# One order of blocks for each engine, in place of one order for all, in a hybrid decoder layer

### What does this kernel compute?

```python
h = layer_norm(x, ln_in_g, ln_in_b)
z = h @ w_in[l]                                   # 1024 -> 1536
y_s5  = s5_mixer(z[..., :512], ...)               # 32 groups of a 64-dim complex diagonal state, gelu, GLU
y_lru = rglru_mixer(z[..., 512:1024], z[..., 1024:], ...)   # conv of width 4, gates, linear recurrence, gelu gate
y = concatenate([rms_norm(y_s5), rms_norm(y_lru)])
h = layer_norm(ALPHA * h + y @ w_mix_out[l], ln1_g[l], ln1_b[l])
mem_n = layer_norm(mem, mem_ln_g[l], mem_ln_b[l])
ca = memory_cross_attention(h, mem_n, w_q[l], w_k[l], w_v[l], w_o[l])   # 4 heads of 256
h = layer_norm(ALPHA * h + ca, ln2_g[l], ln2_b[l])
ff = jnp.square(jax.nn.relu(h @ w_ff1[l])) @ w_ff2[l]                   # 1024 -> 4096 -> 1024
h = layer_norm(ALPHA * h + ff, ln3_g[l], ln3_b[l])
```

### Which lines change?

`ORDER` becomes a dictionary with one list for each of the five engines. A strand yields only where the engine in question has work, and most steps are cut to one block: one output block of a projection (before: two), one transpose group of the setup (before: eight), two slices of an affine (before: four). Weight loads (w) and the writing back of copies (k) become strands of their own on GpSimd and SyncE, placed in their lists, and the hooks go. The lists are also new as orders: for example TensorE's list has all 18 setup steps of transposes and lags ahead of the first projection.

```diff
-ORDER = ("""
-f f s s f f f f f f f s f s f m s s f s s f s s f s f s f s s s f s s s s f f f f s s m f f f f m f f m f f m f m m f
...
-""").split()
+ORDER = {
+    "PE": (
+        "fssssssssssssssssssfffffmffffffsssffsssssssssfffmmmmmmmmmmmmmmmmmffmfmfmfmmmfmfffmfmfmfmmmmmmmfmmmmxmxmxmxmxmx"
...
+    "ACT": (
+        "ffsssfsssssssssssssssssffffffffsmmffsfsmsmffffffffssssssssssssmmmmfmmmmmmmmmffmfmfmmfmmffmfmfmmfffmmfmmmmmffmf"
...
+    "DVE": (
+        "fssfssffffssmsmmmmsffffffffffffmffmfmfmmmmmmmmmmmffmffmffmmmffmmffmmffmmfmffmfmfmmxmmfmxmxmmxmmfmxmxxxfxxffxxx"
...
+    "POOL": (
+        "wwwwsmwfwwwwwwfwwwfwwwwwwwwfwwwwwwwwffffffffffff"
+    ),
+    "SP": (
+        "kkksfxskmmkmfmkfmwmwmwwmwfwxwwwkkkwwkwwkkkwkkkkkwkfwkfkwwkwwwwfwzzxwwwwwwwwwwwwwwwwwwwwwfwwwfwwwwwwwfwzzxwwwww"
...
-    def in_order(f, x, y, z, m, s, each):
+    def in_order(engine, f, x, y, z, m, s, **own):
 
         live = {"f": (step for n in range(NCH) for step in f(n)), "x": (step for n in range(NCH) for step in x(n)),
                 "y": (step for n in range(NCH) for step in y(n)), "z": (step for n in range(NCH) for step in z(n)),
-                "m": m(), "s": s()}
-        for s in ORDER:
-            assert next(live[s], "end") != "end", s
-            each()
+                "m": m(), "s": s(), **{name: steps() for name, steps in own.items()}}
+        for name in ORDER[engine]:
+            assert next(live[name], "end") != "end", (engine, name)
...
             for kt in range(8):
                 ins = PE.matmul(b[:], w[:, m % 4, kt, :], rhs(kt), start=kt == 0, stop=kt == 7)
             ins.then_inc(S[mm], 1)
-            if m % 2:
-                yield
+            yield
...
-    def act_affine(f, k, h, dst, r, gname, bname):
-        for kt in range(4 * h, 4 * h + 4):
+    def act_affine(f, k, dst, r, gname, bname):
+        for kt in range(8):
             if kt % 2 == 0:
                 ACT.wait_ge(S[f + "nrm"], 4 * k + kt // 2 + 1)
             ACT.activation(dst[:, kt, :], r[:, kt, :], AF.Identity, bias=vc(bname, kt),
                            scale=vc(gname, kt)).then_inc(S[f + "aff"], 1)
+            if kt % 2:
+                yield
...
-    def pool_top_up():
-
-        upto = min(used[fills["step"]["pool"]] + 4, len(tiles))
-        fills["step"]["pool"] += 1
-        while fills["pool"] < upto:
-            n = fills["pool"]
-            if tiles[n][1] == "cast":
+    def pool_tiles():
+        for n, (src, kind, keep, done) in enumerate(tiles):
+            if kind == "cast":
                 slot_free(POOL, n)
-                POOL.dma_start(out=ring[n % 4][:, 0:tiles[n][0].shape[1]], in_=tiles[n][0]).then_inc(S[f"cast{n % 4}"], 16)
-            fills["pool"] += 1
+                POOL.dma_start(out=ring[n % 4][:, 0:src.shape[1]], in_=src).then_inc(S[f"cast{n % 4}"], 16)
+                yield
...
+    def sp_tiles():
+        seen = set()
+        for n, (src, kind, keep, done) in enumerate(tiles):
+            if kind == "cast":
+                continue
...
+            slot_free(SP, n)
+            SP.dma_start(out=ring[n % 4][:, 0:src.shape[1]], in_=src).then_inc(S[f"ring{n % 4}"], 16)
+            yield
+
+    def sp_keeps():
+        for n, (src, kind, keep, done) in enumerate(tiles):
+            if kind == "cast" and keep is not None:
                 SP.wait_ge(*landed[n])
...
+                SP.dma_start(out=keep, in_=ring[n % 4][:, 0:src.shape[1]]).then_inc(S[f"keep{n % 4}"], 16)
+                yield
...
     def sp_x(n):
         if n == 0:
             SP.wait_ge(S["su_zd"], 2)
             SP.wait_ge(S["su_G"], 8)
+        if n == 1:
+            SP.wait_ge(S["d_scb"], 32)
+            SP.wait_ge(S["kv_mm"], 16)
```

More of the change, by code:

```diff
@@ L296, in vc, with none @@
         return vecs[:, c:c + 1]
-    def in_order(f, x, y, z, m, s, each):
+    def in_order(engine, f, x, y, z, m, s, **own):
         live = {"f": (step for n in range(NCH) for step in f(n)), "x": (step for n in range(NCH) for step in x(n)),
                 "y": (step for n in range(NCH) for step in y(n)), "z": (step for n in range(NCH) for step in z(n)),
-                "m": m(), "s": s()}
-        for s in ORDER:
-            assert next(live[s], "end") != "end", s
-            each()
-        for s in live:
-            assert next(live[s], "end") == "end", s
+                "m": m(), "s": s(), **{name: steps() for name, steps in own.items()}}
+        for name in ORDER[engine]:
+            assert next(live[name], "end") != "end", (engine, name)
+        for name in live:
+            assert next(live[name], "end") == "end", (engine, name)
+    def none(n=0):
+        return iter(())
     BF = Banks(bank[6:8])
@@ L376, in pe_program @@
     def pe_program():
-        in_order(pe_f, pe_x, pe_y, pe_z, pe_m, pe_s, pe_used)
+        in_order("PE", pe_f, pe_x, pe_y, none, pe_m, pe_s)
     def pe_s():
-        for _ in range(7):
-            yield
         PE.wait_ge(S["d_ident"], 16)
         PE.wait_ge(S["su_G"], 4)
[L385 to L389, removed]
+        for q in range(16):
+            pe_setup_in(q)
             yield
         PE.wait_ge(S["su_F0"], 1)
[L392 to L396, removed]
+        for i in range(2):
+            pe_setup_lags(i)
+            yield
         PE.wait_ge(S["consts"], 3)
@@ L399, in pe_s, with pe_setup_in @@
         for j in range(4):
[L400 to L412, removed]
+            for i in range(3):
+                pe_setup_shifts(j, i)
+                yield
+    def pe_setup_in(q):
+        b = claim(BX, ("T", q), "su_T", q + 1)
+        for half in range(2):
+            for ri in range(2):
+                c0 = 256 * half + 128 * ri
+                ins = PE.transpose(b[:, c0:c0 + 128], Gall[:, ri, q, half].rearrange("p a b -> p (a b)"), ident[:])
+        ins.then_inc(S["su_tr"], 1)
     def pe_setup_lags(i):
@@ L424, in pe_setup_lags, with pe_setup_shifts @@
         ins.then_inc(S["su_zp"], 1)
[L426 to L434, removed]
+    def pe_setup_shifts(j, i):
+        b = claim(BX, ("W", j, i), "su_w", 3 * j + i + 1)
+        for to in range(4):
+            up = (96, 96, 128)[i] - 32 * to
+            ins = PE.matmul(b[:].rearrange("p (q s) -> p q s", q=4)[:, :, 32 * to:32 * to + 32], wide[:, up:up + 128],
+                            Zs[:, 4 * j:4 * j + 4, (1, 0, 0)[i], :], start=True, stop=True)
+        ins.then_inc(S["su_wp"], 1)
     def pe_m():
-        yield
-        yield
         bm = claim(BY, "m_mean", "m_mean", 2)
@@ L552, in pe_states_tile, with pe_glu, pe_gates @@
         return ring_take("b", k, "st_ps", 4 * n + 2 * k + 2)[:].rearrange("p (q h r s) -> p q h r s", q=8, h=2, r=2)
[L554 to L567, removed]
+    def pe_glu(n, w, m):
+        b = claim(BF, ("g", n, m), "sg", 4 * n + m + 1)
+        for kt in range(4):
+            ins = PE.matmul(b[:], w[:, kt, m * 128:(m + 1) * 128], U[:, kt, :], start=kt == 0, stop=kt == 3)
+        ins.then_inc(S["glu_mm"], 1)
+    def pe_gates(n, t):
+        PE.wait_ge(S["l_xcb"], 4 * n + t + 1)
+        b = claim(BF, ("lr", n, t), "l_r", 4 * n + t + 1)
+        PE.matmul(b[:], wab[:, 0, t, :], xcb[:, t, :], start=True, stop=True).then_inc(S["l_pr"], 1)
+        b = claim(BF, ("li", n, t), "l_i", 4 * n + t + 1)
+        PE.matmul(b[:], wab[:, 1, t, :], xcb[:, t, :], start=True, stop=True).then_inc(S["l_pi"], 1)
     def pe_rms(f, n, sq4):
@@ L603, in pe_f @@
         yield
-        yield
-        yield
         pe_states_in(n, 3, w)
         yield
[L608 to L621, removed]
+        for j in range(4):
+            pe_states_out(n, j)
+            yield
         if n == 0:
@@ L625, in pe_f @@
         yield
-        for _ in range(4):
-            yield
+        pe_gates(n, 1)
+        yield
         w = ring_take("glu", 0, "glu_mm", 4 * n + 4)[:, 0:2048].rearrange("p (kt c) -> p kt c", kt=4)
         PE.wait_ge(S["d_yg"], 256 * (n + 1))
-        pe_glu(n, w, 0)
+        for m in range(4):
+            pe_glu(n, w, m)
+            yield
+        pe_gates(n, 2)
         yield
[L632 to L636, removed]
+        pe_gates(n, 3)
         yield
@@ L1548, in act_f @@
         yield
-        act_affine("n_", n, 0, hb, xt, "ln_in_g", "ln_in_b")
-        yield
-        yield
-        act_affine("n_", n, 1, hb, xt, "ln_in_g", "ln_in_b")
-        yield
+        yield from act_affine("n_", n, hb, xt, "ln_in_g", "ln_in_b")
         for m in range(12):
@@ L1574, in act_f @@
         yield
-        for _ in range(10):
-            yield
         act_states_out(n, 0)
-        yield
         yield
@@ L1743, in pool_program, with pool_s @@
         POOL.wait_ge(S["d_xt1"], 16)
-        for n in range(4):
-            first(n)
-        fills["pool"] = 4
+        in_order("POOL", pool_f, none, none, none, pool_m, pool_s, w=pool_tiles)
+    def pool_s():
         POOL.dma_start(out=wab[:], in_=wab_d).then_inc(S["d_wab"], 16)
@@ L1749, in pool_program @@
```

(47 more changed lines are left out.)

240 lines of the change are left out of this document (65 added, 175 removed).

### Where does the old version spend its time?

How to read it: one execution, slowest core, us unless ns; L and a number is a source line. 1 busy time by engine, 2 the same in 40 slices (tenths; PEclk the granted TensorE clock), 3 DMA queues, 4 the chain that set the end, 5 groups by cost and what they waited for, 6 DMA issues and landing times.

```text
span 1960.6 us, 30081 instructions; the slowest of 8 cores (1950.0 to 1960.6 us)
## 1 busy us (share of the span) xinstructions
PE 1733.0 (88%) x9340; PEld 811.5 (41%) x9340; DVE 1421.2 (72%) x2486; ACT 1061.5 (54%) x1730; POOL 159.2 (8%) x293
## 2 busy tenths in 40 slices
PE   3948774699699999999999999999899999999996
PEld 1733232244344444444444454344444443444442
DVE  6786658865778687776887788768886797664444
ACT  6755454654356556556466555654655565344332
POOL 0220011002200011001100110010100010000000
PEclk9869997899899999999999999999999999999998
DMA  8677875578988755466646664565547653634351
GB/s 169 183 204 151 214 247 163 150 227 228 244 202 272 240 203 191 151 210 230 227 172 215 225 220 169 176 231 207 191 132 265 205 200 145 230 117 169 129 193 65
DMA packets 84665, 380.39 MB, mean 194 GB/s; under 512 B 10272, under 2 KB 22816, under 8 KB 50080
## 3 DMA queue, kind: packets, MB, share of 16 engines
q1 hardware_dynamic: 71328, 336.78, 50.0%
q0 software_dynamic: 13184, 41.70, 11.9%
HBM read 330.99 MB, written 70.25 MB: 205 GB/s over the span
## 4 chain that ended last, share of the span: by engine, by line
PE 61%; DVE 18%; issue 8%; DMA 7%; ACT 5%; DVEq 0%; POOL 0%; SPq 0%; ACTq 0%; POOLq 0%
PE bank L509 24%; PE bank L743 11%; PE bank L490 5%; PE bank L491 4%; PE bank L670 3%; PE bank L718 3%; PE bank L373 2%; DVE R L1029 2%; DMA bf_ff2a<-ring 1%; DVE R L1019 1%; PE bank L453 1%; PE bank L558 1%; DVE xc L1053 1%; PE bank L422 1%; DMA sc_a<-ST 1%
## 5 line engine op out<-in xcount | busy, mean ns | idle before, releaser
L509 PE MATMUL bank<-h2b,ring 128*128 128x512 bf16 x1920 | 430.4, 381 | 15.2 <-ACT rl L1686 9.7
L743 PE MATMUL bank<-ffb,ring 128*128 128x512 bf16 x1536 | 339.8, 379 | 3.5 <-DVE R L1321 2.4
L509 PEld LDWEIGHTS bank<-h2b,ring 128*128 128x128 bf16 x1920 | 186.5, 98 | 242.2 <-issue 28.1
L1308 DVE TENSOR_TENSOR ffb<-rl 128x512 bf16<-128x512 f32 x256 | 171.3, 689 | 152.1 <-ACT rl L1686 150.4
L1686 ACT ACTIVATE rl<-bank 128x512 f32<-128x512 f32 x256 | 148.0, 593 | 175.8 <-PE bank L509 134.0
L743 PEld LDWEIGHTS bank<-ffb,ring 128*128 128x128 bf16 x1536 | 149.0, 98 | 182.2 <-issue 5.3
L1630 ACT ACTIVATE bb<-R,avec 128x512 bf16<-128x512 f32 x128 | 85.2, 713 | 128.7 <-DVE R L1246 128.6
L509 PE MATMUL bank<-hb,ring 128*128 128x512 bf16 x640 | 141.5, 379 | 4.5 <-ACT UG L1566 2.4
L1246 DVE SCALAR_TENSOR_TENSOR R<-R,avec,bank 128x512 f32<-128x512 f32 x128 | 92.0, 743 | 46.1 <-PE bank L509 17.0
L1771 POOL DMA_DIRECT2D U<-UG x128 | 69.4, 552 | 663.1 <-ACT UG L1559 661.2
L1649 ACT ACTIVATE P<-bank,s_max 128x256 bf16<-128x256 f32 x128 | 59.2, 472 | 90.1 <-DVE s_max L1257 90.0
(11 more groups left out here) (280 smaller groups left out, 3039.3 us busy)
## 6 DMA issues: line engine op xcount, KB each, us to landing
ring<-bf_ff1a SPq DMA_DIRECT2D x28, 1024.0 KB, 5.1
ring<-bf_ff2a SPq DMA_DIRECT2D x28, 1024.0 KB, 6.4
ring<-bf_ff1b SPq DMA_DIRECT2D x28, 1024.0 KB, 7.0
ring<-bf_ff2b SPq DMA_DIRECT2D x28, 1024.0 KB, 4.9
ring<-sc_c SPq DMA_DIRECT2D x28, 896.0 KB, 6.1
ring<-bf_in SPq DMA_DIRECT2D x21, 1024.0 KB, 8.3
xt<-xT SPq DMA_DIRECT2D x16, 1024.0 KB, 7.6
sc_z<-xt SPq DMA_DIRECT2D x8, 2048.0 KB, 12.1
```

Of the source, the lines that this page charges most:

```text
L509: ins = PE.matmul(b[:], w[:, m % 4, kt, :], rhs(kt), start=kt == 0, stop=kt == 7)
L743: ins = PE.matmul(b[:], w[:, m % 2, kt, :], ffb[:, kt, :], start=kt == 0, stop=kt == 15)
L1308: DVE.tensor_tensor(out=ffb[:, m, :], in0=rl[m % 2][:], in1=rl[m % 2][:], op=ALU.mult).then_inc(S["ffb"], 1)
```

### What were the times without the change?

| what | before |
|---|---|
| median of 3 runs | 1966.34 us (1965.61 to 1966.51) |
| span of the profiled execution, slowest core | 1960.6 us (the cores: 1950.0 to 1960.6) |
| TensorE busy | 88% of the span |
| VectorE busy | 72% |
| ScalarE busy | 54% |
| GpSimd busy | 8% |
| DMA moved | 380.39 MB, mean 194 GB/s |

### Did it help?

The kernel needs nearly the same time, 0.15% more.

| | before | after |
|---|---|---|
| median over the runs taken side by side (19 of each) | 1965.62 us | 1968.19 us |
| ratio after / before, 95% interval | | 1.0015 (1.0009 to 1.0022) |
| span of the profiled execution, slowest core | 1960.6 us | 1966.1 us |
| TensorE busy | 88% | 88% |
| mean span of the eight cores, profiled execution | 1955.8 us | 1956.8 us |

The kernel is slower by a sixth of a per cent, about 3 us. A gain of 32 us had been forecast. In some executions of any of these kernels the cores of one die, or of both, show a lower granted clock and take some per cent longer; the ratios, and the medians given for the experiments, leave such executions out.

The account below looks back on a forecast made before the run. The prediction took TensorE to bound the kernel, so only its idle time could be won: 34 + 3 + 5 - 10 = 32 us, hence 1966 - 32 = 1934 us, range 1900 to 1965.

Parts of the forecast that it names:

- TensorE bounds the kernel, and only its idle time can be won: Whole kernel: TensorE busy 1733 of 1960.6 us; the change adds no arithmetic or bytes, so at most idle time is won.
- A quarter of the first 400 us' idle time comes back, 34 us: Start to 400 us: setup up front on every engine and single-block steps win back 34 of 136 us idle.
- The two waits of the old start: Before 400 us: 13.8 us waiting for hb and 13.3 us of state matmuls waiting for VectorE, both blamed on order.
- Setup taken up front helps: Start: setup first on every engine, counted within the 34 us gain and within some 10 us of cost.
- 3 us come back from 400 to 600 us: From 400 to 600 us: perhaps 3 of 21 us of TensorE's idle time return.
- 5 of 52 us come back in the long middle, 600 to 1900 us: The 1300 us after 600 us: TensorE already 96% busy, 5 of 52 us idle return.
- The tail holds one chunk's last normalisation, which no order removes: Last 60 us: 18.7 us of TensorE idle time, held by one chunk's last normalisation, cannot be won by reordering.
- The casts and the later first projection cost 10 us: Casts in crowded DMA (0.86, 400 to 600 us) and setup ahead of the first projection cost some 10 us.
- The clock may rise with fuller work, left out: First 400 us: granted clock of 0.86 and 0.87 may rise with fuller work; no gain was counted.
- Slower if an engine's own list stalls it, 2 us in each chunk, 1982 us: All eight chunks: misjudged block durations stall in-order engines 2 us each, startup gain lost, about 1982 us; slower by over 0.2%: 0.19.

### Why was the prediction wrong?

The changed kernel takes 1968.19 us against 1965.62, where 1934 had been forecast. The main cause: the start won about half of what it was to win, and the stretch just before the end, where a small gain had been expected, gave most of it back. Over the mean of six cores, TensorE's idle time up to 600 us fell from 150.0 to 135.8 us, by 14, where 27 had been forecast. From 1700 to 1900 us it rose from 2.6 to 14.0, by 11, and the low clock that follows such waits cost up to another 4 us there. At the end the new order has only 7 steps of chunk 6's feed-forward part (about 23 us) to lay under chunk 7's attention, where the old one has 29 (about 75 us).

That an end without cover costs this much is shown by a run. It was the old order with nothing changed but the place of chunk 6's last seven feed-forward steps, which were done ahead of the output projection of chunk 7's attention, so that nothing lay under its last normalisation. It was slower by a ratio of 1.0063 (1.0039 to 1.0086), 12 us, with the same 6.4 us wait for the attention's normalised output as in the changed kernel. That the new order would win as much with more cover at its end is not shown.

Step by step:

- *TensorE bounds the kernel, and only its idle time can be won.* Right as a bound: it is 88% busy before and after. Idle time fell by 5.2 us in all (221.4 to 216.2), and busy time, which the forecast held fixed, rose by 6.0.
- *A quarter of the first 400 us' idle time comes back, 34 us.* A step that failed by its size: idle time fell from 131.5 to 114.0 us, by 17.5. The two waits of the old start did not simply go; one of 12.8 us for the first projection's input was replaced by one of 19.4 us in the normalisation ahead of it.
- *Setup taken up front helps.* Wrong. The forecast had the setup first on both sides, as a part of the 34 us and of the 10 us of cost. With the old order up to the setup, so that the first projection stands among the setup's steps, and the new order from there, the kernel took 1962.1 us, a ratio of 0.9984 (0.9964 to 1.0003) to the kernel before, against 1.0015 (1.0009 to 1.0022) for the change as made: about 6 us are lost by the setup first. The gain of the start comes from the orders behind it, which start chunk 0's feed-forward part at 332 us instead of 382.
- *3 us come back from 400 to 600 us.* Idle time rose by 3.3 us there.
- *5 of 52 us come back in the long middle, 600 to 1900 us.* This is the step that failed by its mechanism. Idle time there rose from 52 to 61 us, and all of the rise lies from 1700 us on. The question was asked only of what an order can remove, not of what it can add: the stretch from 1700 to 1850 us, 98% busy before (147.35 of 150 us), is busy because the old order keeps feed-forward steps in hand for it. An engine's list with the same steps earlier must have fewer later. With three of the changed kernel's last seven such steps moved behind chunk 7's attention the wait of 6.4 us went, one of 5.3 us came elsewhere, and the time stayed (ratio 1.0017). From 600 to 1700 us idle time fell by 2.3 us, with a clock loss 5.8 us larger (6.9 us against 1.1). That is more than chance: every profile with the old order in this stretch lost 1.1 to 3.2 us to the low clock, every one with the new order 6.9 or more. In the kernel after the clock falls on all eight cores between 1246 and 1262 us, in the kernel before on none. Waits for the second product's weights grew there from 2.1 to 7.7 us, so the new order of the loads cost something too; it was not tested by itself.
- *The tail holds one chunk's last normalisation, which no order removes.* Right: from 1900 us on idle time is 19.3 us before and after. But the loss stands just ahead of it.
- *The casts and the later first projection cost 10 us.* The later projection is real (78.5 instead of 35.6 us, mean of eight cores), and the 6 us above are the price of that beginning. The DMA engines are fuller (0.91 to 0.94 from 330 to 530 us, before 0.77 to 0.80). With half of the feed-forward copies' writing left out the start had 10 us less idle time, but the kernel gained nothing (1.0027, 1.0010 to 1.0044, against 1.0015), while the same cut gave the old order 3 us. So what the fuller DMA costs in the whole time was not found.
- *The clock may rise with fuller work, left out.* The estimated loss rose, from 43.3 to 54.2 us. Profiled executions of the same old start differ by 3 us (42.2 and 45.4), so the 1 us up to 600 us says nothing. Up to 4 us are lost at the end, where every profile of the old order with its covered end shows 0, and 4 to 6 from 600 to 1700 us.
- *Slower if an engine's own list stalls it, 2 us in each chunk, 1982 us.* The kernel did come out slower, but in another way: from 600 to 1700 us idle time did not rise (49.4 to 47.1).
- *Not in the prediction: the time is that of the slowest core.* In repeated runs the slowest core lies 10.4 us above the mean of the eight instead of about 6, while the mean is 1956.5 us against 1957.5 and 1959.0 of the kernel before. These three means are of different occasions; in the profiled executions the mean rose by 1.0 us (1955.8 to 1956.8). So the mean core is between 1 us slower and 2.5 us quicker, and 4 us of wider spread are more than the whole measured slowdown. The wider spread shows on one chip too: with three steps at the end moved, the new order had 12.1 us there and the kernel before 6.2. What widens it stays open. With 8 MB less to write in the start the distance stayed, 12.0 us, though the DMA engines were still fuller there than before (0.85 against 0.79 on one core). The bare end is at most a small part: in the old order it gave 7.7 us.

The forecast sum was 34 + 3 + 5 - 10 = 32 us. Measured in the same terms of idle time, mean of six cores: 17.5 - 3.3 + 2.3 = 16.5 us up to 1700 us, less 11.4 behind it, is 5 us. Busy time took 6 us, which leaves the mean core about where it was, and the wider spread made the result a loss.

Also open: whether the new start and the old end can be had together. That needs an order with chunk 7's input projection near 1499 us, as in the old list, and not at 1579; it was not tried. A switch from the old list to the new at chunk 0's feed-forward part cost 37 us more than the new order alone, and one ahead of the setup's end gained 6, so where lists from two schedules are joined matters much.

### What carries over to other kernels?

Before an order is judged by the gaps that it closes, count what it leaves to lay under the last round's chain of dependent steps: here 22 fewer steps there went with 11 us more idle time in a stretch that had looked full. A strand that runs ahead takes its lead from another one, and the lead counts only if it reaches the end; follow the first and last matmul of each strand in both traces. And where the slowest of several cores is the metric, look at their spread beside their mean: here the mean moved by 2.5 us at most and the distance of the slowest core from it by 4.

### What was not expected of the hardware?

The granted clock falls in a wait and stays low while TensorE is busy again. The timeline of the kernel after, core 1, from the longest wait at the end (start us, duration us; idle time before and releaser in brackets):

```profile
1826.82 0.59 PE L496 MATMUL bank<-h2b,ring 128*128 128x512 bf16 x1 [6.40 <-ACT h2b L1394]
1827.20 0.63 PE L497 MATMUL bank<-h2b,ring 128*128 128x512 bf16 x1
1827.63 0.63 PE L496 MATMUL bank<-h2b,ring 128*128 128x512 bf16 x1
...
1834.25 0.63 PE L496 MATMUL bank<-h2b,ring 128*128 128x512 bf16 x1
1834.68 0.53 PE L497 MATMUL bank<-h2b,ring 128*128 128x512 bf16 x1
1835.04 11.17 PE L514 MATMUL bank<-h2b,ring 128*128 128x512 bf16 x51
```

After the 6.4 us wait a matmul starts every 0.43 us, the pace of 1.2 GHz, for 8 us. From 1835.04 us on 51 of them take 11.17 us, 0.22 us each, the pace of 2.4 GHz. So half of the time at the lower clock is lost. (The Trainium skill, "TensorE: Matmul & The Clock Gate", section "HAM oscillation — how this bites in real kernels", prices throttled time in the same way, by 1 - 1.2/2.4; the trace agrees.) The wait of 6.4 us, with the one of 1.3 us behind it at 1830.4 us, thus cost some 3 to 4 us more than its length.

In the stretch from 50 to 100 us, where TensorE does transposes and matmuls of 32 columns, it is idle for only 4.5 to 6 us of the 50, and still lost 10.5 us (before) and 13.5 us (after) to the low clock, by the same estimate.

Between the two levels stands a third. In the kernel before and the kernel after only 0.50 and 1.00 were granted, but in the profiles of all six experiments some cores were granted 0.81 for stretches of 4 to 8 us, two neighbours at the same time. The new order with three steps at its end moved, cores 0 and 1:

```profile
249.50:253.50 4.00, 4.00 (x17) 1.63 (x15) 1.64 (x3) 1.35 (x3) 0.00 (x0) 0.81 0.89 176
249.50:253.50 4.00, 4.00 (x17) 1.68 (x16) 1.06 (x3) 0.65 (x2) 0.00 (x0) 0.81 1.09 181
```

The clock losses given for the experiments count such a stretch at its own level. What sets it off is not shown.

Equal programs on the eight cores end 11 us apart in the old order (1950.0 to 1960.6) and 21 us apart in the new one. The cores of the kernel after (span, mean granted clock):

```profile
core 0: 1950.7 us, clock 0.961
core 1: 1964.4 us, clock 0.955
core 2: 1961.1 us, clock 0.957
core 3: 1945.2 us, clock 0.961
core 4: 1964.9 us, clock 0.958
core 5: 1949.9 us, clock 0.960
core 6: 1966.1 us, clock 0.958
core 7: 1952.0 us, clock 0.960
```

The order among them changes from kernel to kernel (core 3 is the quickest here, and with the old order up to the setup it was the slowest of the eight, 1961.3 us), and over 18 executions of the kernel after six different cores were the slowest, which speaks against one weak core. The spread has a pattern, though. Take the cores two by two, 0 and 1, 2 and 3, and so on: in 66 of 72 such pairs of these executions one core lies above the mean of the eight and its neighbour below, 12.4 us apart in the mean. With the kernel before it is 96 of 120 pairs, and 6.4 and 6.9 us apart on two chips. So much of the wider spread is between neighbours. Why neighbours draw apart was not found.
